# Layer two's experts: rows picked by one-hot products on TensorE in place of a store and a gather

**Profile.** How to read it: one execution, slowest core, us unless ns; L and a number is a source line. 1 busy time by engine, 2 the same in 40 slices (tenths; PEclk the granted TensorE clock), 3 DMA queues, 4 the chain that set the end, 5 groups by cost and what they waited for, 6 DMA issues and landing times.

```text
span 1860.3 us, 30895 instructions
## 1 busy us (share of the span) xinstructions
PE 1761.5 (95%) x13218; PEld 897.9 (48%) x13218; DVE 798.5 (43%) x1624; ACT 357.2 (19%) x776; POOL 228.8 (12%) x313
## 2 busy tenths in 40 slices
PE   7999999999999999999998999999989999888896
PEld 4886567744444444443433886577433333222222
DVE  3995667678511111111112684776242333223232
ACT  3313455622100000000001313565210000000001
POOL 1000341011112121111211001410010000000000
PEclk9999999999999999999999999999999999999999
DMA  9544000086799999999998833001869999999996
GB/s 398 232 153 161 1 1 2 1 351 256 264 401 392 394 397 391 397 391 392 396 397 299 342 153 136 1 24 47 343 255 400 404 403 405 413 407 408 411 411 273
DMA packets 83137, 525.68 MB, mean 283 GB/s; under 512 B 11280, under 2 KB 13600, under 8 KB 24128
## 3 DMA queue, kind: packets, MB, share of 16 engines
q1 hardware_dynamic: 66672, 478.66, 64.0%
q0 software_dynamic: 14128, 44.84, 7.8%
q10 hardware_dynamic: 2208, 0.26, 0.1%
HBM read 506.94 MB, written 16.79 MB: 282 GB/s over the span
## 4 chain that ended last, share of the span: by engine, by line
PE 64%; DMA 22%; DVE 8%; ACT 3%; issue 3%; SPq 1%; POOL 0%; POOLq 0%; DVEq 0%; ACTq 0%
PE psum L1645 14%; PE psum L1639 9%; DMA arena<-in_w_up 8%; PE psum L1648 7%; PE psum L1315 6%; DMA ring<-in_w_up 6%; PE psum L1511 5%; PE psum L1397 5%; PE psum L1273 3%; PE psum L1442 3%; PE psum L1415 2%; PE psum L1371 2%; ACT arena L1096 2%; DMA arena<-in_w_down 2%; DMA ring<-in_w_down 2%
## 5 line engine op out<-in xcount | busy, mean ns | idle before, releaser
L1645 PE MATMUL psum<-ring,arena 128*32 128x512 f32 x1856 | 242.2, 593 | 1.9 <-DMA ring<-in_w_down 1.6
L1639 PE MATMUL psum<-ring,arena 128*64 128x512 f32 x888 | 206.6, 600 | 19.0 <-DMA ring<-in_w_down 12.4
L1182 ACT ACTIVATE arena<-psum 128x768 f32<-128x768 f32 (+1 forms) x32 | 22.5, 704 | 899.0 <-PE psum L1648 466.6
L1639 PE MATMUL psum<-arena 128*64 128x512 f32 x648 | 151.2, 600 | 13.7 <-DMA arena<-in_w_up 7.7
L1511 PE MATMUL psum<-ring,arena 128*128 128x512 f32 x320 | 143.5, 598 | 0.8 <-DVE arena L2032 0.8
L1648 PE MATMUL psum<-ring,arena 128*32 128x256 f32 x1856 | 142.6, 379 | 0.0
L1096 ACT ACTIVATE arena<-psum,smx 128x768 f32<-128x768 f32 (+4 forms) x160 | 119.0, 749 | 95.8 <-DVE smx L2003 95.8
L1639 PEld LDWEIGHTS psum<-ring,arena 128*64 128x64 f32 x888 | 58.3, 136 | 150.8 <-issue 109.2
L2003 DVE TENSOR_REDUCE smx<-psum 128x1 f32<-128x768 f32 (+4 forms) x160 | 115.8, 765 | 29.6 <-PE psum L1355 22.7
L1648 PEld LDWEIGHTS psum<-ring,arena 128*32 128x32 f32 x1856 | 60.3, 110 | 138.8 <-issue 138.8
L1645 PE MATMUL psum<-arena 128*32 128x512 f32 x960 | 125.2, 593 | 0.8 <-DMA arena<-in_w_down 0.8
(11 more groups left out here) (319 smaller groups left out, 2060.0 us busy)
## 6 DMA issues: line engine op xcount, KB each, us to landing
ring<-in_w_down SPq DMA_DIRECT2D x85, 1024.0 KB, 29.4
ring<-in_w_up SPq DMA_DIRECT2D x80, 1024.0 KB, 29.1
ring<-in_w_gate SPq DMA_DIRECT2D x78, 1024.0 KB, 28.9
arena<-in_w_gate SPq DMA_DIRECT2D x50, 1024.0 KB, 29.4
arena<-in_w_up SPq DMA_DIRECT2D x48, 1024.0 KB, 28.6
arena<-in_w_down SPq DMA_DIRECT2D x43, 1024.0 KB, 29.0
ring<-in_w_adat SPq DMA_DIRECT2D x32, 1024.0 KB, 6.4
ring<-in_w_in SPq DMA_DIRECT2D x18, 1024.0 KB, 20.7
```

The costliest lines, as they stand in the source:

```text
L1639: ins = mm(psum[64 * n:64 * n + 64, b * 512:(b + 1) * 512], lhs(k), w[:, n * 512:(n + 1) * 512], start=k == 0, stop=k == KD - 1)
L1645: ins = mm(psum[r0:r0 + 32, b * 512:(b + 1) * 512], lhs(k)[:, 32 * g:32 * g + 32], w[:, n * 512:(n + 1) * 512], start=k == 0, stop=k == KD ...
```

**Old kernel.**

- median of 3 runs: 1862.16 us (1861.97 to 1863.17)
- profiled execution, span from first to last instruction: 1860.3 us
- PE busy: 1761.5 us (95%), 13218 matmul records
- VectorE, ScalarE, POOL busy: 798.5 (43%), 357.2 (19%), 228.8 (12%)
- moved by DMA: 525.68 MB, mean 283 GB/s
- experts of layer two: from 1384 us to the end

**Task.**

```python
def _ec_moe(h, router, w_gate, w_up, w_down):
    B, n, _ = h.shape
    cap = CAPACITY_FACTOR * n // N_EXPERTS
    aff = jax.nn.softmax((h @ router).astype(jnp.float32), axis=-1)
    g, idx = lax.top_k(jnp.swapaxes(aff, 1, 2), cap)
    bidx = jnp.arange(B)[:, None, None]
    xs = h[bidx, idx]
    a = jnp.einsum('becd,edf->becf', xs, w_gate)
    u = jnp.einsum('becd,edf->becf', xs, w_up)
    y = jnp.einsum('becf,efd->becd', jax.nn.silu(a) * u, w_down) * g[..., None].astype(h.dtype)
    return jnp.zeros_like(h).at[bidx, idx].add(y)
```

**Change tried.** Normed rows are no longer stored and gathered. All four row tiles of layer two stay in SBUF (`h_n` has four buffers instead of two). For each expert VectorE compares the 64 token numbers of the expert (laid along the columns) with each partition's own token number, which gives four one-hot matrices of 128 tokens by 64 places (`chosen`). PE multiplies them with the four row tiles (`rows_chosen`: 8 matmuls of 512 columns, the two halves of the row on two halves of the partitions), ScalarE copies the picked rows out of psum (`gathered_kept`) and PE transposes them in 4 blocks of 128 x 128. To lay the numbers along the columns, PE multiplies them once per expert with the identity (`tokens_along`), 16 small matmuls at the start in the place of the filler; ScalarE keeps them in bf16, less 256. Expert e + 2 is picked in the middle of down e; expert 0 before the first product and expert 1 in the middle of it. VectorE's and ScalarE's loops over experts are written out instead of looping.

The space that the four row tiles take comes from the weights: `EXTRA[1]` has 7 stretches instead of 9, `EARLY` is 3 instead of 4, so that there are 19 places.

```diff
-    h_n = [area(BIG + 9216 - D * n, D) for n in range(2)]
+    h_n = [area(BIG + 9488 + D * t, D) for t in range(NX)]
...
-    xg = [area(BIG + 10240, D), area(MOE1 + 1536, D)]
+    xg = [area(BIG + 10240, D), area(MOE1 + 1536, 512)]
+    slot_tokens = area(MOE1 + 2048, 512).bitcast(BF16).rearrange("p (e m) -> p e m", e=NE)
+    chosen = area(MOE1 + 3584, NX, CAPX)
...
-    EXTRA = [LATE, [BIG + 11536 + SLOT * n for n in range(4)] + LATE[0:4] + [BIG + 9488]]
-    EARLY = [0, 4]
+    EXTRA = [LATE, [BIG + 13584 + SLOT * n for n in range(3)] + LATE[0:4]]
+    EARLY = [0, 3]
...
-                    if l == DEPTH - 1 and m == TURN[l] - 1:
-                        for j in range(2):
-                            sp.wait_ge(*LS[l](f"stn{j}", 16 * len(range(j, nq(l), 2))))
...
-            if l == DEPTH - 1:
-                with pool.Fori(0, NE - 2) as e:
-                    pool.wait_ge(*L("gat", e * 16 + 32))
-                    pool.wait_ge(*L("xt", e + 2))
-                    pool.tensor_copy(gidx[0:n_tok, :], iT[0:n_tok, bass.ds(e + 2, 1)]).then_inc(L["gi"], 1)
-                    pool.wait_ge(*L("gi", e + 1))
-                    pool.tensor_tensor(perch[:, 0, :], perch[:, 4, :], perch[:, 4, :], ALU.add)
-                    gather()
-                continue
...
+            def gathered_kept(e):
+
+                act.wait_ge(*L("xtl", e + 1))
+                if e:
+                    act.wait_ge(*L("xt", e))
+                act.activation(xg[l], bank(0), ACT.Copy).then_inc(L["xsl"], 1)
...
+            if l == DEPTH - 1:
+                gathered_kept(0)
+                act.wait_ge(*L("rows", 3))
+                act.activation(slot_tokens[:, 1:NE, :].rearrange("p e m -> p (e m)"), bank(6, CAPX * (NE - 1), CAPX), ACT.Copy).then_inc(L["ri"], 1)
+                gathered_kept(1)
+                for e, _ in body_experts(act, written_out=True):
+                    silu(e, unit_no(l, e, UP) if e == 0 else unit_no(l, e, GATE + 4 - UNITS_E))
+                    if e:
+                        gathered_kept(e + 1)
...
+                if last:
+                    pe.wait_ge(*L("xsl", e + 1))
+                    for j in range(4):
+                        ins = tr(bank(0, P, j * P), xg[l][:, j * P:(j + 1) * P], ident[:])
...
+            def rows_chosen(e):
+
+                pe.wait_ge(*L("gi", e + 1))
+                if e == 0:
+                    pe.wait_ge(*L("oxn", nq(l)))
+                for blk in range(NX):
+                    for h in range(2):
+                        ins = mm(psum[64 * h:64 * h + 64, 0:512], chosen[:, blk, :], h_n[blk][:, 512 * h:512 * h + 512],
+                                 start=blk == 0, stop=blk == NX - 1)
+                ins.then_inc(L["xtl"], 1)
...
-                kept_busy(5, 4)
+                tokens_along(range(0, 1))
+                tokens_along(range(1, 3))
+                rows_chosen(0)
+                tokens_along(range(3, 7))
                 turn_rows(0)
-                kept_busy(5, 1)
+                tokens_along(range(7, NE))
                 pe.wait_ge(*L("xs", 1))
-                product(0, GATE0, 2, latent_in(0), context_in(0))
+                product(0, GATE0, 2, latent_in(0), context_in(0), lambda e: rows_chosen(1))
...
-                product(e, DOWN, 6, latent_mid, context_mid)
+                product(e, DOWN, 6, latent_mid, context_mid,
+                        (lambda e: rows_chosen(e + 2)) if last and e + 2 < NE else None)
...
+            def rows_marked(e):
+
+                if e:
+                    dve.wait_ge(*L("xtl", e))
+                    dve.wait_ge(*L("ri", 2))
+                    row = slot_tokens[:, e, :]
+                else:
+                    dve.wait_ge(*L("rows", 2))
+                    row = bank(1, CAPX)
+                tt(chosen, row.unsqueeze(1).broadcast_to([P, NX, CAPX]), own_token[:].unsqueeze(2).broadcast_to([P, NX, CAPX]),
+                   ALU.is_equal).then_inc(L["gi"], 1)
...
+                if last and e + 2 < NE:
+                    rows_marked(e + 2)
...
+            dlink(dve, stt(ahead[:, 0:P], ident[:], 1.0, ahead_no[:, 0:P], ALU.mult, ALU.mult, accum_out=own_token[:, 0:1]))
+            for b in range(NX - 1, -1, -1):
+                ins = ts(own_token[:, b:b + 1], own_token[:, 0:1], float(P * b - SEQ // 2), None, ALU.add)
+            dlink(dve, ins)
```

More of the change, by code:

```diff
@@ L544, in signals @@
         s |= dict(sc=16 * NE, sk=16 * NE, yf=NE + 1, gi=3 * (NE - 2), sa=0, ad=0) if both else dict(
-            sc=0, sk=0, yf=0, gi=NE - 2, sa=2 * NE + 1, ad=2 * NE)
+            sc=0, sk=0, yf=0, gi=0, sa=2 * NE + 1, ad=2 * NE)
+        if not both:
+            s |= dict(rows=3, ri=2, gi=NE, xtl=NE, xsl=NE, gl=0, gat=0)
         s |= {f"nx{j}": 16 * len(range(j + 3, NB, 3)) for j in range(3)}
@@ L549, in signals @@
             s |= {f"stx{j}": 0 for j in range(3)}
-        s |= {f"stn{j}": 16 * len(range(j, n, 2)) for j in range(2)}
+        s |= {f"stn{j}": 16 * len(range(j, n, 2)) * both for j in range(2)}
         return s
@@ L914, in gather @@
                                         ).then_inc(L["gat"], 16)
[L916 to L925 removed]
+            for j in range(2):
+                pool.wait_ge(*L(f"stn{j}", 16 * len(range(j, nq(l), 2))))
+            pool.wait_ge(*L("ri", 2))
+            pool.indirect_dma_start(out=xg[l][CAPX:CAP, :], out_offset=None, in_=xnd,
+                                    in_offset=bass.IndirectOffsetOnAxis(ap=cidx[:, 0:1], axis=0)
+                                    ).then_inc(L["gat"], 16)
+            pool.wait_ge(*L("gl", 16))
             pool.wait_ge(*L("gat", 16))
@@ L1145, in _ @@
                 act.wait_ge(*L("x1", t + 1))
-                if t >= 2:
+                if t >= 2 and l < DEPTH - 1:
                     act.wait_ge(*L("ot", t - 1))
@@ L1168, in _ @@
             if l == DEPTH - 1:
-                act.wait_ge(*L("stn0", 16 * len(range(0, nq(l), 2))))
-                act.wait_ge(*L("stn1", 16 * len(range(1, nq(l), 2))))
                 second_gates_kept()
@@ L1619, in turn_rows, with tokens_along @@
             def turn_rows(e):
-                pe.wait_ge(*L("gat", e * 16 + 16))
-                rows, step = (CAPX, CAPX) if last else (CAP, P)
-                for k in range(KD):
-                    ins = tr(bank(0, rows, k * step), xg[l][0:rows, k * P:(k + 1) * P], ident[0:rows, 0:rows])
-                ins.then_inc(L["xt"], 1)
+                if last:
[3 more added lines that the diff above has]
+                else:
+                    pe.wait_ge(*L("gat", e * 16 + 16))
+                    for k in range(KD):
+                        ins = tr(bank(0, CAP, k * P), xg[l][0:CAP, k * P:(k + 1) * P], ident[0:CAP, 0:CAP])
+                ins.then_inc(L["xt"], 1)
+            def rows_chosen(e):
[7 more added lines that the diff above has]
+                ins.then_inc(L["xtl"], 1)
+            def tokens_along(experts):
+                for e in experts:
+                    ins = mm(bank(6, CAPX, CAPX * e) if e else bank(1, CAPX), first[0:CAPX, e:e + 1].broadcast_to([CAPX, P]), ident[0:CAPX, 0:CAPX],
+                             start=True, stop=True)
+                if experts[-1] in (0, NE - 1):
+                    ins.then_inc(L["rows"], 1)
             def product(e, m0, b, lhs, lhs_c, between=None):
@@ L2179, in latents_merged @@
                 dlink(dve, tt(apart[:], apart[:], first[:], ALU.mult))
+                if last:
+                    stt(first[:], high[:, NE:2 * NE], -float(SEQ // 2), apart[:], ALU.add, ALU.add).then_inc(L["ri"], 1)
                 tt(gT[:, 0, :], low_v, high[:, 0:NE], ALU.max)
                 dlink(dve, tt(token[:], high[:, NE:2 * NE], apart[:], ALU.add))
+                if last:
+                    dve.wait_ge(*L("ri", 1))
+                    return
                 dve.tensor_copy(iT[0:CAPX, :], token[0:CAPX, :]).then_inc(L["ri"], 1)
@@ L2206, in _ @@
                 dve.wait_ge(*L(f"ox{t % 3}", 16 * (t // 3 + 1)))
-                if last and t >= 2:
-                    dve.wait_ge(*L("ot", t - 1))
-                    dve.wait_ge(*L(f"stn{t % 2}", 16 * (t // 2)))
                 part = row_n(l, t) if last else o_t
@@ L2263, in gated @@
             def gated(e, units_done):
-                if last and isinstance(e, int) and e == 0:
-                    dve.wait_ge(*L("stn1", 16 * len(range(1, nq(l), 2))))
                 dve.wait_ge(free, units_done)
@@ L2338, in _ @@
                 ahead_sums(AHEAD_UNITS - 1)
-            for e, par in body_experts(dve):
+            for e, par in body_experts(dve, written_out=last):
                 first_one = isinstance(e, int) and e == 0
```

39 lines of the change are left out of this document (18 added, 21 removed).

**After the run.** About level: a run takes 0.45% more time than it did.

| | before | changed |
|---|---|---|
| median | 1862.07 us (4 runs, 1861.16 to 1863.17) | 1870.24 us (4 runs, 1869.31 to 1870.70) |
| ratio | 1 | 1.0045, 95% interval 1.0031 to 1.0060 |
| span of the profiled run | 1860.3 us | 1868.1 us |
| PE busy | 1761.5 us (95%) | 1803.5 us (97%) |
| moved by DMA | 525.68 MB | 519.43 MB |

The change makes the kernel 8.2 us slower. The forecast was 1871.2 us, range 1867 to 1877.

The account below looks back on a forecast made before the run. PE was to become the bound of layer two's whole expert stage: 53.3 us of picks - 0.8 transposes + 1.1 start = 53.6, against 44.6 us of waiting, so 1862.2 + 9.0 = 1871.2 us, range 1867 to 1877.

Parts of the forecast that it names:

- The bound: Layer two's experts: weights bind only after 1545 us; PE waits 44.6 us in all; the later of two finishes counts.
- The picks: Eight added f32 matmuls per expert on PE: 3.55 us each group, fifteen behind the first product, 53.3 us.
- The start: Before the first product: a chain replaces filler and gather, half clock costs 1.7 us; start at 1385.1, +1.1 us.
- The sum: PE's finish of the expert stage: 53.6 us of new work against 44.6 us of waiting, 9.0 us later.
- The stream: Weight loads of layer two: 173 loads at 2.49 us from about 1387, last weight landing near 1821.
- rival 1: Expert stage: the stream stays the bound, picks fit into PE's waits; 20 us earlier, 1842 us; chance 0.07.
- Two signs that did not come: In the new profile's expert stage: DMA share under 1.01, loads landing a few us after issue instead of 28.
- The places: Weight buffers, 19 instead of 21: two lost cost nothing behind the lead; 5.0 us if the added work were free.
- Rival 2: Picks in the expert stage: eight matmuls take 2.8 to 3.1 us, no change, 1860 to 1865 us; chance 0.04.
- Rival 3: Chain around each expert's pick: a new wait, copy's 0.6 us exposed, 9 us more, 1880 us; chance 0.04.

Follow-up runs that it names:

- e1: Kernel before plus eight unread matmuls of a pick's shape where the changed kernel picks, gathers and 21 places kept: 1868.74 us against 1861.27.
- e3: Changed kernel with 17 places for weights instead of 19: 1869.78 us against 1861.27 for the kernel before, ratio 1.0043.
- e4: Changed kernel with four instead of eight matmuls per pick from expert 1 on: 1847.19 us against 1861.27 for the kernel before.
- e12: Changed kernel, f32 picks, with one filler matmul ahead of the token numbers and one behind: 1868.73 us against 1862.65 for the kernel before.
- e5: Changed kernel with normed rows as two bf16 parts, picked by sixteen bf16 matmuls: 1847.47 us against 1861.91 for the kernel before.
- e6: Changed kernel with two-bf16-part picks, nine small matmuls moved behind the first product's first quarter, expert 1's pick to its last: 1847.42 us against 1861.91.
- e7: Changed kernel, f32 picks, nine small matmuls moved behind the first product's first quarter, expert 1's pick to its last: 1872.61 us against 1861.91.
- e9: Changed kernel with two-bf16-part picks, moved small matmuls and eight fillers in PE's start: 1848.40 us against 1861.94 for the kernel before.
- e11: Changed kernel with two-bf16-part picks, moved small matmuls and three fillers fitted to PE's idle start: 1844.28 us against 1862.65 for the kernel before.
- e8: Kernel before with two gathers instead of sixteen, experts 2 to 15 reusing expert 1's rows: 1838.72 us against 1861.91.
- e2: Kernel before with 19 places for weights instead of 21, and without the lost place's wait: 1866.61 us against 1861.27.

**Why the prediction was right, step by step.**

**The bound.** Two finishes and the later one: e1, e3 and e4 show each side of it. The 44.6 us that PE stood waiting was the number on which the sign hung; it came from starts of instructions. The sum of the wait table, 32.0 us, would have given 1862.2 + 53.6 - 32.0 = 1883.8 us, 13.6 too high.

**The picks.** Predicted 3.55 us, measured 3.43: inside a product eight matmuls are spaced like those beside them, 0.43 us from start to start (a product's sixteen take 6.91 us there, 1437.87 to 1444.78). 15 x 3.43 = 51.5 us instead of 53.3.

**The start.** Predicted 1385.1, measured 1386.14. The half clock came in the same place (0.51 from 1377.3 to 1380.7) and cost its 1.7 us (e12). What I had hidden was not all hidden: the nine small matmuls take 2.15 us (1383.99 to 1386.14) beside 1.42 us of VectorE's work, the four ahead of the transposes 1.03 us beside a copy of 0.60. I had costed them at nothing and named the cover, but not compared the lengths.

**The sum.** 51.5 - 0.7 + 2.1 - 44.6 = 8.3 us; the last up product moved by 8.16, the medians by 8.2. Forecast 9.0: two errors of opposite sign, the picks 1.8 us too dear and the start 1.0 us too cheap. That they nearly cancel is luck; either one alone would have given 7.2 or 10.0 us, still inside the range.

**The stream.** Predicted end 1821, measured 1826.6: 1.1 us of that is its restart at 1388.1 instead of 1387. The rest is what the 173 loads take beyond 431 us. The forecast had 3 us for it; here it is 7.6 (1388.12 to 1826.65), and in the nine kernels with 19 places and no gathers (this one, e4, e5, e6, e7 and e9 to e12) the 173 loads take 437.4 to 439.3 us. The windows of the changed kernel put some 4 us of it at the restart (167 GB/s in 1380 to 1400, 411 in 1400 to 1420) and the rest behind the last bytes. Nothing hung on it here, but it is part of why rival 1's 1842 us was too low (e4 1847.2, e11 1844.3). A gather was costed at 1.7 us and measured at 1.66 (e8).

**Two signs that did not come.** The prediction wanted a DMA share under 1.01 and loads that land a few us after their issue. Measured were 1.01 in the late stretch and about 14 us. The sum itself had said so: the weights of an expert take 29.9 us and PE's work 29.8 (measured 29.65), so the stream has hardly any idle time left. Both engines run full. PE's finish is the later one because the stream starts the stage up to 19 loads ahead; with two places fewer the stream ended 5.1 us later and PE's finish stayed where it was (e3: 1840.61).

**The places.** Costed at nothing under PE's bound (e3), at 5.0 us where the stream is the bound (e2: 5.3).

**Rivals.** Rival 1 was the right mechanism at another price: at 1.7 us per pick it happens (e4, e5). Rival 2 needed 2.8 to 3.1 us for a pick; it took 3.43. The rule of the Trainium skill (Perfetto Trace Analysis, section Identifying the Most-Contended Engine), the most used resource first, pointed to a real 23 us; the change lost them because it paid with the resource that was next, PE, at 88% in the late stretch; the runs decide for the two finishes, not for the rule. Rival 3 left no trace: the waits table is empty.

**What to carry to other kernels.**

When a stage is bound by transfers only in its second half, add up what the other engine waits there, from starts of instructions, and treat it as a budget for the whole stage: work that fits into it costs nothing by this sum (no run put a smaller piece into the kernel before), and what goes over it is paid in full (e1), whatever the transfers gain. Then price the replacement per unit against that budget and look for a cheaper form before giving the idea up; here the same picks in two bf16 parts turned +8 us into -14 (e5), and with the start put right into -18 (e11). And what is to be hidden needs both lengths, the cover's as well.

**What the runs showed of the hardware that was not expected.**

- In e5 the clock was granted at 0.50 from 1380.7 to 1390.9 while the records show PE busy for 3.40 of 3.40 us in each of three windows. A PE that the records show as full can still stand at half clock; and PE had not been idle long before it fell (the longest gaps listed from 1373 on are 1.0 us). From 1380.53 to 1387.50 PE ran seventeen small transposes and narrow matmuls. The changed kernel runs the same seventeen, but behind a float32 pick instead of a bf16 one, and there the clock read 0.99 from 1380.7 to 1384.1. What makes the difference was not tried by itself; with wide fillers between the small matmuls the clock read 1.00 at the start in all four kernels that had them (e9 to e12).
- A gather of 64 rows (0.26 MB) takes 1.66 us from a stream of 1 MB loads, 2.7 times its bytes.
- A small float32 matmul that streams only 64 columns (64x64) costs 0.24 us (nine in 2.15 us), more than half of one of the pick's with 512 columns (0.43 us), and a fourteenth of the whole pick.
